# Attention stage with split one-pass scores and a deeper tile pipeline, in a two-layer mixer and expert kernel

**Profile.** How to read it: one execution, slowest core, us unless ns; L and a number is a source line. 1 busy time by engine, 2 the same in 40 slices (tenths; PEclk the granted TensorE clock), 3 DMA queues, 4 the chain that set the end, 5 groups by cost and what they waited for, 6 DMA issues and landing times. The chain is left out here.

```text
span 4670.9 us, 59809 instructions
## 1 busy us (share of the span) xinstructions
PE 3848.6 (82%) x23374; PEld 3334.8 (71%) x23374; DVE 1296.1 (28%) x2147; ACT 1092.6 (23%) x2301; POOL 192.8 (4%) x275
## 2 busy tenths in 40 slices
PE   7779977774459489999996999967778849999994
PEld 1269855553444389999995999766664549999994
DVE  0131124444552510000003111177772250000001
ACT  0131113333431111111114111144431111121122
POOL 0000000000000000000000000000000000000000
PEclk9889977676679599999997999978888769999997
DMA  9612120000323167877881221111114228887783
GB/s 327 245 60 82 48 65 17 16 6 2 108 85 124 63 225 267 281 275 267 281 284 59 100 84 64 54 56 55 55 40 150 95 85 285 274 286 258 273 289 116
DMA packets 325041, 677.84 MB, mean 145 GB/s; under 512 B 20033, under 2 KB 43234, under 8 KB 324762
## 3 DMA queue, kind: packets, MB, share of 16 engines
q1 hardware_dynamic: 294668, 571.49, 33.8%
q0 software_dynamic: 27760, 103.72, 8.0%
q10 hardware_dynamic: 2498, 1.03, 0.1%
HBM read 592.95 MB, written 83.76 MB: 145 GB/s over the span
## 5 line engine op out<-in xcount | busy, mean ns | idle before, releaser
L1772 PE MATMUL ps<-moe_xT,weights 128*128 128x144 f32 x8192 | 1017.9, 287 | 7.0 <-DVE moe_acc L1892 3.7
L1772 PEld LDWEIGHTS ps<-moe_xT,weights 128*128 128x128 f32 x8192 | 1011.2, 191 | 9.4 <-issue 5.3
L1796 PE MATMUL ps<-moe_hid,weights 128*128 128x144 f32 x4096 | 510.3, 287 | 1.4 <-DVE moe_hid L1879 1.4
L1796 PEld LDWEIGHTS ps<-moe_hid,weights 128*128 128x128 f32 x4096 | 503.4, 190 | 4.4 <-DVE moe_hid L1879 1.9
L1879 DVE TENSOR_TENSOR moe_hid<-moe_silu,ps 128x144 f32<-128x144 f32 x256 | 77.9, 304 | 1374.8 <-ACT moe_silu L1843 1374.8
L1843 ACT ACTIVATE moe_silu<-ps 128x144 f32<-128x144 f32 x256 | 74.5, 291 | 930.1 <-PE ps L1772 930.1
L1475 PE MATMUL ps<-weights,hT 128*128 128x512 f32 x576 | 264.2, 620 | 20.6 <-DVE out_tmp L1502 16.3
L599 PE MATMUL ps<-in_c_h_hi,in_c_w_hi 128*128 (+1 forms) x768 | 261.7, 341 | 13.4 <-DVE weights_lo L570 11.6
L599 PE MATMUL ps<-hT_lo,in_c_w_hi 128*128 (+1 forms) x768 | 260.0, 338 | 0.0
L599 PE MATMUL ps<-in_c_h_hi,weights_lo 128*128 (+1 forms) x768 | 257.8, 336 | 0.0
L1475 PEld LDWEIGHTS ps<-weights,hT 128*128 128x128 f32 x576 | 113.4, 199 | 162.7 <-issue 139.9
(11 more groups left out here) (393 smaller groups left out, 5222.2 us busy)
## 6 DMA issues: line engine op xcount, KB each, us to landing
weights<-in_w_gate_e SPq DMA_DIRECT2D x64, 2048.0 KB, 8.8
weights<-in_w_up_e SPq DMA_DIRECT2D x64, 2048.0 KB, 14.0
weights<-in_w_down_e SPq DMA_DIRECT2D x64, 2048.0 KB, 10.1
weights<-in_w_ada SPq DMA_DIRECT2D x24, 2048.0 KB, 7.9
weights<-in_w_in_c SPq DMA_DIRECT2D x10, 2048.0 KB, 8.3
feature_rows<-in_c_stage SPq DMA_DIRECT2D x96, 192.0 KB, 1.9
weights<-in_w_in_ab SPq DMA_DIRECT2D x7, 2048.0 KB, 7.7
token_rows<-in_ab_stage SPq DMA_DIRECT2D x36, 256.0 KB, 2.0
```

The source lines that it names most:

```text
L1772: mm = pe.matmul(K.ps[:, a:a + CAP], K.W[:, slot, k, col:col + P], xT[:, k, :], start=(k == 0), stop=(k == KT - 1))
L1796: mm = pe.matmul(K.ps[:, DN[dt % 2]:DN[dt % 2] + CAP], K.W[:, slot, k, col:col + P], hid[:, k, :], start=(k == 0), stop=(k == KT - 1))
```

**Old kernel.**

| | before |
|---|---|
| time, median of 3 | 4671.08 us |
| profiled execution: own time | 4672.8 us |
| profiled execution: span | 4670.9 us |
| granted TensorE clock, mean | 0.879 |
| PE busy over the span | 3848.6 us (82%) |
| DVE busy | 1296.1 us (28%) |
| ACT busy | 1092.6 us (23%) |
| POOL busy | 192.8 us (4%) |
| score matmuls (L769), first and last start | 663.6 us, 1109.5 us |

**Task.**

```python
def diff_attention(q, k, v, lam):
    ...
    def one_block(qblk):
        s = jnp.einsum('bqhjd,bkhjd->bhjqk', qblk, k).astype(jnp.float32) * scale
        p = jax.nn.softmax(s, axis=-1)
        a = p[:, :, 0] - lam * p[:, :, 1]
        return jnp.einsum('bhqk,bkhe->bqhe', a.astype(v.dtype), v)
...
    o_a = rms_norm(diff_attention(aq, keys, vals, lam), g_attn) * (1.0 - lam_init)
```

**Modification.** The scores are formed from operands of type float32r that are split in two: the keys' high and low parts stand in the upper and lower 64 rows of one operand, the queries' high part stands in both halves and their low part in one. Two matmuls over 128 rows, high and low queries, replace each one over 64. The wait structure becomes a pipeline: the transposes of a tile stand between the score halves of the next, the product comes behind them, the output tile is taken raw (its sum of squares by ScalarE, its inverse root by a power on GpSimd), and transposed back three tiles later in the same bank as the mix. The division by the first map's sum is left out, since the output is normalised after it; the norm's epsilon is scaled with that sum instead. The rotation goes in place on GpSimd (for the first head's queries on VectorE). The table of sines and cosines is stored narrower.

```diff
-        qr, tmp = sb("qr", [P, NS, P]), sb("tmp", [P, NS, P])
-        kr = sb("kr", [P, NS, P])
-        rope = sb("rope", [P, 2, NS, P])
-        qT, kT = sb("qT", [P, T]), sb("kT", [P, NK * P])
+        tmp = sb("tmp", [P, NS, P])
+        rope = sb("rope", [P, 3, NS, DQK // 2])
+        kA = [sb(f"kA{j}", [P, NK * P], F32R) for j in range(2)]
+        qH = [sb(f"qH{j}", [P, T], F32R) for j in range(2)]
+        qL = [sb(f"qL{j}", [P, T], F32R) for j in range(2)]
...
+            turn = Steps(eng, sem)
+            turn.base = base
+            y = src[:, off:off + NS]
+            x = y.rearrange("p t (j a f) -> p t j a f", j=2, a=2)
+            tp = t.rearrange("p t (j a f) -> p t j a f", j=2, a=2)
+            wide = [rope[:, i].unsqueeze(2).to_broadcast([P, NS, n, DQK // 2]) for i, n in enumerate((4, 2, 2))]
+            eng.wait_ge(come, h * per + per)
+            turn.did(eng.tensor_tensor(tp[:, :, :, 0], x[:, :, :, 1], wide[1], ALU.mult))
+            turn.did(eng.tensor_tensor(tp[:, :, :, 1], x[:, :, :, 0], wide[2], ALU.mult))
+            turn.wait()
+            y4 = y.rearrange("p t (g f) -> p t g f", g=4)
+            turn.did(eng.tensor_tensor(y4, y4, wide[0], ALU.mult))
+            turn.wait()
+            eng.tensor_tensor(y, y, t, ALU.add).then_inc(roped, 1)
...
+                def rescale(h, i):
+                    pool.wait_ge(s["squared"], h * NT + (i + 1))
+                    pool.wait_ge(s["tiny"], h * NT * 3 + 3 * i + 2)
+                    pool.sem_inc(s["order"], 1)
+                    b = slice(i % 2, i % 2 + 1)
+                    pool.tensor_tensor(norm[:, b], ss[:, b], en[:, i % 4:i % 4 + 1], ALU.add).then_inc(s["norm"], 1)
+                    pool.wait_ge(s["norm"], h * NT * 2 + 2 * i + 2)
+                    pool.tensor_tensor(rs[:, b], norm[:, b], half_down[:], ALU.pow).then_inc(s["norm"], 1)
+                    pool.wait_ge(s["norm"], h * NT * 2 + 2 * i + 3)
+                    if i >= 2:
+                        pool.wait_ge(s["turned"], h * SESSIONS + session(i - 2 + LAG, 2 if i - 2 + LAG < NT else 0) + 1)
+                    pool.sem_inc(s["order"], 1)
+                    pool.tensor_scalar(o[:, i % 2], raw[:, i % 2], rs[:, b], None, ALU.mult).then_inc(s["scaled"], 1)
+                def head(h, more):
+                    for i in range(NT):
+                        if more and i == 0:
+                            pool.wait_ge(s["k_turned"], h + 1)
+                            pool.sem_inc(s["order"], 1)
+                            load_k(h + 1)
+                            pool.wait_ge(s["q_turned"], h + 1)
+                            pool.sem_inc(s["order"], 1)
+                            load_q(h + 1)
+                        rescale(h, i)
+                        if more and i == 2:
+                            pool.wait_ge(s["k_roped"], h + 1)
+                            rotate(pool, 1, h + 1, tmp[:], s["rope_pool"], h * 6 + 3)
+                        if more and i == 5:
+                            pool.wait_ge(s["k_roped"], h + 2)
+                            rotate(pool, 0, h + 1, tmp[:], s["rope_pool"], h * 6 + 6)
+                    if more:
+                        pool.wait_ge(s["q_roped"], h + 2)
+                        pool.wait_ge(s["av"], (h + 1) * NT)
+                        pool.sem_inc(s["order"], 1)
+                        load_v(h + 1)
...
+                def score(h, i, j):
+                    k0, n = keys_of(i)
+                    if i == 0:
+                        pe.wait_ge(s["k_split"], h * 2 + 4)
+                        pe.wait_ge(s["q_split"], h * 2 + 2)
+                    else:
+                        pe.wait_ge(s["expd"], h * 2 * NT + (2 * (i - 1) + j + 1))
+                    for c, w in chunks(n):
+                        a = R[j] + c * PIECE
+                        for part in (qH, qL):
+                            mm = pe.matmul(K.ps[:, a:a + w], part[j][:, q_cols(i)], kA[j][:, k0 + c * CH:k0 + c * CH + w],
+                                           start=part is qH, stop=part is qL)
+                    mm.then_inc(s["scored"], 1)
+                def turn(h, n, r):
+                    if n <= NT and r >= len(rounds(keys_of(n - 1)[1])):
+                        return
+                    p, done = of_session(n, r)
+                    if p and r == 0:
+                        pe.wait_ge(s["mixed"], h * NT + n)
+                    if done is not None:
+                        pe.wait_ge(s["scaled"], h * NT + done + 1)
+                    pe.wait_ge(s["tr_free"], h * SESSIONS + session(n, r) + 1)
+                    at = TR
+                    if p:
+                        for y in range(p[0], p[0] + p[1]):
+                            mm = pe.transpose(K.ps[:, at:at + P], p0[(n - 1) % 3][:, y * P:(y + 1) * P], K.c("ident"))
+                            at += P
+                    if done is not None:
+                        mm = pe.transpose(K.ps[:, at:at + P], o[:, done % 2], K.c("ident"))
+                    mm.then_inc(s["turned"], 1)
+                def product(h, i):
+                    k0, n = keys_of(i)
+                    pe.wait_ge(s["tr_free"], h * SESSIONS + session(i + 1, len(rounds(n)) - 1) + 2)
+                    if i == 0:
+                        pe.wait_ge(s["v_in"], h * 32 + 32)
+                    pe.wait_ge(s["raw_out"], h * NT + i + 1)
+                    for y in range(n):
+                        mm = pe.matmul(K.ps[:, AV:AV + P], aT[:, y * P:(y + 1) * P], v[:, k0 // P + y], start=(y == 0), stop=(y == n - 1))
+                    mm.then_inc(s["av"], 1)
+                def between(h, more, n, j):
+                    if n < NT:
+                        score(h, n, j)
+                    elif more and n == NT:
+                        pe.wait_ge(s["expd"], h * 2 * NT + (2 * (NT - 1) + j + 1))
+                        if j == 0:
+                            turn_k(h + 1)
+                        else:
+                            turn_q(h + 1)
+                    elif more and n == NT + 2:
+                        score(h + 1, 0, j)
...
+                    for n in range(NT + LAG):
+                        if n:
+                            turn(h, n, 0)
+                        between(h, more, n + 1, 0)
+                        if 0 < n <= NT:
+                            turn(h, n, 1)
+                        between(h, more, n + 1, 1)
+                        if 0 < n <= NT:
+                            turn(h, n, 2)
+                            product(h, n - 1)
...
+                    for to in range(2):
+                        act.activation(qH[j][half(to)], K.ps[half(j), R[1]:R[1] + T], ACT.Copy, scale=SC).then_inc(s["q_hi"], 1)
...
+                        ins = act.copy(aT[:, p[0] * P:(p[0] + p[1]) * P], K.ps[:, TR:TR + p[1] * P])
+                        at += p[1] * P
+                    if done is not None:
+                        ins = act.activation(K.hT[:, bass.ds(h, 1), q_cols(done)].rearrange("p a t -> p (a t)"), K.ps[:, at:at + P],
+                                             ACT.Copy, scale=gs[:, bass.ds(h, 1)])
+                    ins.then_inc(s["tr_free"], 1)
...
+                def take_raw(h, i):
+                    act.wait_ge(s["av"], h * NT + (i + 1))
+                    if i >= 2:
+                        act.wait_ge(s["scaled"], h * NT + (i - 1))
+                    act.copy(raw[:, i % 2], K.ps[:, AV:AV + P]).then_inc(s["raw_out"], 1)
+                    act.wait_ge(s["raw_out"], h * NT + (i + 2))
+                    act.activation(sq[:], raw[:, i % 2], ACT.Square, accum_out=ss[:, i % 2:i % 2 + 1]).then_inc(s["squared"], 1)
...
+                    for n in range(NT + LAG):
+                        if n < NT:
+                            exp(h, n, 0)
+                            exp(h, n, 1)
+                        if more and n == NT:
+                            copy_k(h + 1, 0)
+                            copy_k(h + 1, 1)
+                        if n:
+                            copy_turned(h, n, 0)
+                        if 0 <= n - 2 < NT:
+                            take_raw(h, n - 2)
+                        if 0 < n <= NT:
+                            copy_turned(h, n, 1)
+                            copy_turned(h, n, 2)
+                        if more and n == NT:
+                            copy_q(h + 1, 0)
+                            copy_q(h + 1, 1)
                 over_heads(act, head)
             @block.vector
...
+                def split_k(h, j):
+                    dve.wait_ge(s["k_hi"], h * 2 + j + 1)
+                    dve.tensor_tensor(kA[j][half(1 - j)], K.ps[half(j), R[0]:R[0] + NK * P], kA[j][half(j)].bitcast(F32),
+                                      ALU.subtract).then_inc(s["k_split"], 1)
+                def split_q(h, j):
+                    dve.wait_ge(s["q_hi"], h * 4 + 2 * j + 2)
```

(120 more changed lines are left out.)

106 lines of the change are left out of this document (25 added, 81 removed).

**Forecast.** TensorE at a reduced clock was taken to bound the attention stage. Savings of 15 us a head, 60 us over four heads, plus 10 us from a higher clock gave 4671 - 70 = 4601 us, range 4540 to 4665.

**Effect.** Run time went down by 2.6%.

The changed kernel takes 4547.93 us (median of 4 runs, 4545.73 to 4551.74) against 4673.26 us on the same chip before: ratio 0.9735, 95% interval 0.9716 to 0.9753, some 125 us less. The forecast was 4601 us in a range of 4540 to 4665.

The account below looks back on a forecast made before the run.

Parts of the forecast that it names:

- TensorE bounds the stage, at a reduced clock: Attention stage: TensorE busy 78.97 of 102 us at a granted clock of 0.70; a head takes 116 us with its boundary.
- Twelve one-pass matmuls cost 4.1 us, 1.1 more than before: Scores of a tile: twelve matmuls of 384 columns over 128 rows at 0.341 us each, against 2.95 us before.
- Tiles of 10.6 us: New tile loop: products 3.6, wait for last transpose copy 0.8, ten transposes 1.8, scores 4.4 us; before, some 11.2 us.
- The transposes between the halves close the waits for ScalarE: Within a tile: transposes placed between score halves fill the gaps where PE waits for ScalarE to empty the one transpose bank.
- Row maximum and mixing run beside the products and hardly add: Behind the second score half: row maximum of about 1.3 us and mixing, last step 1.42 us, hidden beside the products.
- Startup unchanged: Before the attention stage's first scores: the change was to cost or save no time there.
- The boundary between two heads gives 3 us: End of each head: loses root, table loads and wide normalisation, gains four scaled q copies and four splits; 3 us less.
- The way to the other side: Score matmuls slow to 0.55 us, tiles take 13.4 us, GpSimd's rotations delay rescaling: 4700 us; slower by over 0.3% given 0.10.

**Why the prediction was right in direction and short in size.**

**The main cause.** The score matmuls became one-pass matmuls (float32r in place of float32: 0.17 us in place of 0.71 for 384 columns at the upper clock level) over all 128 rows. Put alone into the old kernel, with operands that were not split and so without the splitting's copies, such scores took 82 us of the 125 off (4595 us). They work twice: the scores themselves were busy 102 us in place of 144, and the rest of TensorE's work ran at a higher clock, the unchanged products with the values 108 us in place of 131. That a part of this is the clock, not the passes, is shown by scores that stayed four-pass and were only widened from 64 to 128 rows: the granted clock went from 0.70 to 0.83 and 0.85 at the same busy share of 75%, the products fell to 104 us, and the time by 28 us, although the scores themselves took 148 us for 144. The second cause is the order, transposes between the two score halves: with the transposes put back behind both halves in the changed kernel, 41 us went back. What else is new was worth little: with four-pass scores and the old order 0.12% (about 6 us), and with one-pass scores and the old order the changed kernel stood at 0.9822 of the time before, where the old one with such scores stood at 0.9825.

**TensorE bounds the stage, at a reduced clock: right.** All the gain lies in the stage, and PE's busy time fell by 115 us of the 126 that the span lost. The stage went from 463 to 331 us, 116 to 83 us a head, where 101 were forecast.

**"Twelve one-pass matmuls cost 4.1 us, 1.1 more than before": wrong, and this is the step that failed.** (The forecast's sum of a tile took 4.4 us for them, with no reason for the 0.3.) Both numbers of the difference were misread. The 0.341 us were the length of a record; the records of neighbouring matmuls overlap, and at the upper clock level the starts are 0.17 us apart within a half, so that twelve take 2.1 to 2.3 us. The 2.95 us for the old scores came from one tile, the shortest of the head: others took 3.57 to 5.61 us, and the mean was 144.0 / 32 = 4.5 us. Over both clock levels, one-pass scores in the old kernel took 101.8 / 32 = 3.2 us a tile. So the term is 1.3 us less a tile, not 1.1 more; 2.4 us in 32 tiles are some 77 us, against the 55 us by which the whole forecast fell short.

**"Tiles of 10.6 us": wrong.** Undisturbed tiles take 6.5 us. Beside the scores it was the products with the values: 3.6 us were forecast, 2.27 us measured at the upper level. The prediction gave the clock 10 us in all; the products alone fell by 48 us (130.8 to 82.7) with nothing in them changed.

**"The transposes between the halves close the waits for ScalarE": right,** but what this gave is only in part those waits. Before the transposes TensorE waited 52.6 us for ScalarE in the old kernel, 43.8 us with the order put back, and 5.5 us in the changed kernel, which waits 30.7 us for VectorE's mix there instead. With the order put back TensorE was idle 27 us more over the stage, 7.5 us of it before the transposes and some 19 us at the ends of the heads, and busy 25 us more: the products rose from 82.7 to 99.9 us and the granted clock fell from 0.84 to 0.80.

**"Row maximum and mixing run beside the products and hardly add": wrong once the tile is short.** Of the 30.7 us for the mix, 3.4 to 3.5 us stand at the start of each of the four heads, 3.71 us beside each of the three key rotations on GpSimd, and the rest in waits of 0.17 to 0.55 us. Beside a key rotation VectorE's mixing step took 3.58 us in place of 1.42. With GpSimd's six rotations, keys and queries of the second to fourth head, left out, the kernel took 4517 us, 31 us less; no mixing step was over 1.42 us, the waits for the mix fell to 20.4 us, and the second head's first score came 11.8 us sooner. The Trainium skill, "SBUF — State Buffer", Who interferes with whom, says that a VectorE instruction with two SBUF inputs contends with a GpSimd instruction that reads SBUF, and that the port pair the two engines share is an exclusive lock; this trace agrees, with 3.58 us beside the rotation and 1.42 us without.

**"Startup unchanged": nearly;** the first score came 5.6 us later in the changed kernel.

**"The boundary between two heads gives 3 us": wrong.** From the short tile's last scores to the next head's first scores, the old kernel took 781.45 - 761.59 = 19.9 us and the new one 753.20 - 728.14 = 25.1 us: 4.35 us of it TensorE waits for the rotated queries, and behind them stand four scaled copies and the splits of the queries.

**The way to the other side** priced the one-pass matmuls at 0.55 us each at the low clock, for 4700 us in all. At the lower level they started 0.32 us apart, twelve in 3.8 us, so its price was too high from the start: even there they cost less than the old scores at that level (5.3 to 5.6 us). That GpSimd's rotations get in the way is true, at 31 us.

The two large errors, scores and products, lay on one side; the waits for the mix, the boundary and the startup lay on the other and made up part of them. That the time, 4548 us, still fell inside the range, 8 us from its lower edge, owes more to the width of the range and to this offset than to the sum.

**The two parts are not additive.** Putting the transposes between the halves gained 0.87% with one-pass scores and 0.36% with four-pass ones, each uncertain by 0.2 to 0.25%. In both it took 27 to 30 us of TensorE's idle time away, but with four-pass scores it added 22 us of busy time. The four-pass matmuls of the two maps used different halves of the array's rows and ran partly at the same time: 2.96 us for both together, 2 x 2.13 us when transposes stood between them, both at the upper clock level. The new order destroys that overlap; the one-pass scores use all rows and have none to lose. The Trainium skill, "TensorE: Matmul & The Clock Gate", Part 3: Packing small matmuls — row/col tiling, The mechanism, says that each part of the array can hold its own weights and compute its own output, so that such matmuls overlap; the trace agrees in kind, with a gain here of 4.26 / 2.96 = 1.4 for two.

**What stays open.** The widened scores lose that overlap too, so it was not told apart for certain whether the clock rose because all rows were in use or because no two matmuls overlapped. One measurement speaks against the second: with four-pass scores over 64 rows in separate halves, which do not overlap, the granted clock over the stage was 0.76, for 0.71 with the halves together in the same kernel and 0.85 with the widened scores in the old one. But the order of the work differs between these kernels. The kernels with one-pass or widened scores in the old structure also form other values, each map being the sum of both, but with the values intact the changed kernel in the old order shows a like step, a granted clock of 0.71 with four-pass scores and 0.80 with one-pass ones. Why a product at the upper level in one tile stands at the lower in the next, at like gaps, was not settled either.

**What to carry to other kernels.**

Take the cost of a pipelined matmul from the distance between starts, and the cost of a group from its sum over the stage divided by its count; one tile of a kernel whose clock switches is no sample. Where a stage runs at a reduced clock, look at whether its matmuls fill the rows of the array: widening them here took 28 us off the kernel, although they themselves got no cheaper. Before pulling two 64-row matmuls apart to fill gaps, check whether they were overlapping.

**What the runs showed of the hardware that was not expected.**

- Same busy share, other clock: 74 to 75% busy at 0.69 and 0.70 with 64-row scores, at 0.83 and 0.85 with 128-row scores. In the old kernel the clock stood at 0.50 and 0.51 through products and 64-row scores that kept TensorE busy without a gap from 729.5 to 739.2 us (windows view of the kernel before):

```profile
729.50:733.60 4.10, 4.09 (x18) 3.92 (x18) 2.30 (x3) 0.00 (x0) 0.00 (x0) 0.50 0.00 0
733.60:739.20 5.60, 5.60 (x14) 3.01 (x13) 1.31 (x1) 0.53 (x3) 0.00 (x0) 0.51 0.00 0
```

- Two 64-row four-pass score maps back to back take 2.96 us, and 4.26 us when separated, both at the upper level.
- A one-pass matmul of 384 columns with a new stationary operand each time starts every 0.17 us at the upper level and every 0.32 us at the lower; the weight loads, 0.19 us each at the upper level, run beside the matmuls.
- A VectorE operation with two SBUF inputs (the mixing step) grew from 1.42 to 3.58 us beside GpSimd's tensor operations, and TensorE waited 3.71 us for it. Out of two of the three such waits it came at the lower clock level (four transposes in 1.1 us, and after the first wait the next six score matmuls 0.32 us apart), out of the third at the upper (four transposes in 0.66 us).
